# Tiles 0 to 2 of a mixing layer in one dense order, with buffers of their own

## The edit

- The spatial weights are turned right behind the first v products, ahead of tile 2's rows, and copied with another order of the loops; the scalar weights for the samples follow later in a step of their own.
- Tile 2's u is multiplied column block by column block instead of in two halves of the sum.
- ScalarE runs the gelus of all v ahead of those of u; tile 2's v, each tile's C, accumulators and v statistics have own buffers. Tile 1's C stands where tile 0's raw u was, in the place of the output weights, whose load now waits for tile 1's z as well.
- Tile 0's v is scaled with its gain by VectorE instead of GpSimd.
- TensorE, ScalarE, VectorE run tiles 0 to 2 in one new order, by blocks of four; the rows of tile 3 are turned behind tile 2's spatial product. The first row tiles of x are loaded ahead of six small loads.

```diff
--- before.py
+++ after.py
@@
     bF, _ = take("bF", 32, F32)
-    hb, _ = many("hb", 2, D, BF16)
+    hb, hb_off = many("hb", 2, D, BF16)
+    vg2 = [at("vg%d" % (4 + j), hb_off + 2048 * j, DA, F32) for j in range(2)]
     hT = [take("hT0", 8 * TILE, BF16)[0], take("hT1", 8 * (TILE + 18), BF16)[0], hT2]
@@
     zhist = at("zhist", f1Ts_off + 512, 128, F32)
+    stat6 = at("stat6", f1Ts_off, 144, F32)
     rsS, _ = take("rsS", 16, F32)
@@
     def vg_of(i, j):
-        return vgs[2 + j if i == 1 else j]
+        return vg2[j] if i == 2 else vgs[2 + j if i == 1 else j]
 
     def vn_flag(i):
-        return vnp_done if i < 3 else vn_done
+        return vnp_done if i in (1, 2) else vn_done
+
+    def cs_of(i, c):
+        return ur[0][:, c * TILE:(c + 1) * TILE] if i == 1 else Cs[c if i < 3 else c % 2]
+
+    def acc_of(i, c):
+        return acc[c if i < 3 else c % 2]
 
@@
     def v_stat(n):
-        c = 24 + n % 2 * 24
-        return [stat[:, c + 8 * q:c + 8 * q + 8] for q in range(3)]
+        t, c = (stat6, n * 24) if n < 6 else (stat, 24 + n % 2 * 24)
+        return [t[:, c + 8 * q:c + 8 * q + 8] for q in range(3)]
 
@@
 
+        def u_whole(i):
+            for c in range(4):
+                o = c % 2 * TILE
+                if o == 0:
+                    pair, before = banks.fixed(U_BANKS[i][c // 2], ur_done, (i, c // 2))
+                    pe.wait_ge(*before)
+                home["u", i, c] = pair[:, o:o + TILE]
+                ins = projection(pair, i, "u", c, o)
+                if o:
+                    ins.then_inc(*ps_u.up((i, c)))
+
         def v_open(i, j):
@@
             for half in range(2):
-                ps, before = banks.take(wmT_done, half)
+                ps, before = banks.fixed(3 + half, wmT_done, half)
                 home["wst", half] = ps
...
                 ins.then_inc(*ps_set.up(("wst", half)))
+
+        def first_weights():
             ps, before = banks.take(set_done, "scw")
@@
         v_open(0, 1)
+        spatial_setup()
         a_transposes(2, 0)
...
         ada_cols(0)
-        u_part(2, 0)
-        u_part(2, 1)
-        spatial_setup()
+        first_weights()
+        u_whole(2)
+        ada_cols(1)
         v_open(2, 0)
-        ada_cols(1)
+        bias_row_of_v()
         v_open(2, 1)
-        bias_row_of_v()
-        bias_cols("u")
         for i in range(3):
...
             v_close(i, 1)
-        banks.ring, banks.i = [0, 1, 2, 5], 0
+        bias_cols("u")
         bias_cols("C")
+        banks.ring, banks.i = [2, 5, 0, 6, 1, 7], 0
         for c in range(4):
             c_of(0, c)
+        c_of(1, 0)
+        c_of(1, 1)
         spatial(0, 0)
         spatial(0, 1)
-        banks.ring, banks.i = [1, 2, 5, 0, 6, 3, 4], 0
+        c_of(1, 2)
+        c_of(1, 3)
+        banks.ring, banks.i = [3, 4, 1, 7, 2, 5, 0, 6], 0
         bias_cols("h")
...
             h_of(0, c)
-        spatial(1, 0)
-        spatial(1, 1)
         bias_cols("B")
...
             b(0, c)
-        banks.ring, banks.i = [0, 1, 2, 3, 4, 5, 6], 0
+        spatial(1, 0)
+        spatial(1, 1)
+        for c in range(4):
+            h_of(1, c)
+        for c in range(4):
+            c_of(2, c)
+            b(1, c)
         sample_setup()
-        ch(1, 0)
-        ch(1, 1)
+        for c in range(4):
+            h_of(2, c)
         spatial(2, 0)
         spatial(2, 1)
-        b(1, 0)
-        ch(1, 2)
-        b(1, 1)
-        ch(1, 3)
-        b(1, 2)
-        b(1, 3)
+        a_transposes(3, 0)
+        a_transposes(3, 1)
         ada_cols(4)
-        ch(2, 0)
-        ch(2, 1)
-        b(2, 0)
-        a_transposes(3, 0)
-        ch(2, 2)
-        b(2, 1)
-        a_transposes(3, 1)
-        ch(2, 3)
-        b(2, 2)
+        for c in range(4):
+            b(2, c)
+        banks.ring, banks.i = [0, 1, 2, 3, 4, 5, 6], 0
         ada_cols(5)
-        b(2, 3)
         for i in range(3, NT):
@@
                 act.wait_ge(sq_done, ("A", i - 1, j))
+            if i == 3:
+                act.wait_ge(vnp_done, (2, j))
             if i > 2:
@@
             act.wait_ge(ps_set, ("wst", half))
-            eng.activation(out=wmT.rearrange("p h (t r) -> p r (h t)", r=8)[:, half * 4:half * 4 + 4, :],
-                           in_=home["wst", half].rearrange("p (r t) -> p r t", r=4), func=AF.Copy).then_inc(*wmT_done.up(half))
+            eng.activation(out=wmT.rearrange("p h (t r) -> p (h t) r", r=8)[:, :, half * 4:half * 4 + 4],
+                           in_=home["wst", half].rearrange("p (r t) -> p t r", r=4), func=AF.Copy).then_inc(*wmT_done.up(half))
 
@@
             act.wait_ge(ps_v, (i, j))
-            if i > 1:
-                before = 0 if i == 2 else i - 1
-                act.wait_ge(vn_flag(before), (before, j))
+            if i == 2:
+                act.wait_ge(ps_tr, ("A", 2, j))
+            elif i > 2:
+                before = 0 if i == 3 else i - 1
+                act.wait_ge(vn_done, (before, j))
             eng.activation(out=vg_of(i, j), in_=home["v", i, j], func=AF.Gelu_apprx_tanh).then_inc(*vg_done.up((i, j)))
@@
         def c_of(i, c):
-            s = c if i == 0 else c % 2
             act.wait_ge(ps_C, (i, c))
             act.wait_ge(bias_done, "C")
-            if i:
+            if i == 1:
+                act.wait_ge(u_done, (0, c))
+            elif i == 2:
+                act.wait_ge(z_done, (0, c))
+            elif i:
                 act.wait_ge(z_done, (i, c - 2) if c > 1 else (i - 1, c + 2))
...
             wide = i == 4
-            eng.activation(out=Cs[s], in_=ps[:, 0:TILE], func=AF.Identity,
+            eng.activation(out=cs_of(i, c), in_=ps[:, 0:TILE], func=AF.Identity,
                            bias=bA[:, 4 + c:5 + c]).then_inc(*C_done.up(("main", i, c) if wide else (i, c)))
...
         def tap0(i, c):
-            s = c if i == 0 else c % 2
             act.wait_ge(z_done, (i, c))
-            if i:
+            if i in (1, 2):
+                act.wait_ge(b_done, (i - 1, c))
+            elif i:
                 act.wait_ge(b_done, (i, c - 2) if c > 1 else (i - 1, c + 2))
-            eng.activation(out=acc[s], in_=z3[:, c, 0:TILE], func=AF.Copy,
+            eng.activation(out=acc_of(i, c), in_=z3[:, c, 0:TILE], func=AF.Copy,
                            scale=cst[:, C_CONV + c:C_CONV + c + 1]).then_inc(*tap0_done.up((i, c)))
@@
         a_squares(2, 1)
+        spatial_weights(0)
         a_h(2, 0)
         a_h(2, 1)
+        spatial_weights(1)
         for half in range(2):
             u_raw(2, half)
-        spatial_weights(0)
-        spatial_weights(1)
-        for i in range(3):
-            v(i, 0)
-            v(i, 1)
-            for c in range(4):
-                u(i, c)
-            if i == 0:
-                for c in range(4):
-                    c_of(0, c)
+        v(0, 0)
+        v(0, 1)
+        v(1, 0)
+        v(1, 1)
+        for c in range(4):
+            c_of(0, c)
+        v(2, 0)
+        v(2, 1)
+        for c in range(4):
+            u(0, c)
+        for c in range(4):
+            c_of(1, c)
+        for c in range(4):
+            u(1, c)
         for c in range(4):
             tap0(0, c)
-        ch(1, 0)
-        ch(1, 1)
+        for c in range(4):
+            u(2, c)
         a_squares(3, 0)
-        ch(1, 2)
+        for c in range(4):
+            tap0(1, c)
         a_squares(3, 1)
-        ch(1, 3)
-        ch(2, 0)
-        ch(2, 1)
+        for c in range(4):
+            c_of(2, c)
+        for c in range(4):
+            tap0(2, c)
         a_h(3, 0)
+        a_h(3, 1)
         a_squares(4, 0)
-        ch(2, 2)
-        a_h(3, 1)
         a_squares(4, 1)
-        ch(2, 3)
         for i in range(3, NT):
@@
             tt(v3, v3, rs.unsqueeze(2).broadcast_to([128, 8, 64]), ALU.mult).then_inc(*vn_done.up(("x", i, j)))
-            if i < 3:
+            if i in (1, 2):
                 return
             dve.wait_ge(vn_done, ("x", i, j))
-            dve.wait_ge(ps_sp, (i - 1, j))
+            if i:
+                dve.wait_ge(ps_sp, (i - 1, j))
+            else:
+                dve.wait_ge(g1_done, "gv")
             tt(vn[j], vg_of(i, j), gvB, ALU.mult).then_inc(*vn_done.up((i, j)))
@@
         def ch(i, c):
-            s = c if i == 0 else c % 2
             ps = home["h", i, c]
...
                 dve.wait_ge(z_done, ("hist", i))
-            stt(z3[:, c, 2:2 + TILE], ps[:, 0:TILE], bA[:, 8 + c:9 + c], Cs[s], ALU.add, ALU.mult).then_inc(*z_done.up((i, c)))
+            stt(z3[:, c, 2:2 + TILE], ps[:, 0:TILE], bA[:, 8 + c:9 + c], cs_of(i, c), ALU.add, ALU.mult).then_inc(*z_done.up((i, c)))
             if i == 4:
@@
         def b(i, c):
-            s = c if i == 0 else c % 2
+            t = acc_of(i, c)
             ps = home["B", i, c]
...
             w = C_CONV + 4 + c
-            stt(acc[s], z3[:, c, 1:1 + TILE], cst[:, w:w + 1], acc[s], ALU.mult, ALU.add).then_inc(*tap_done.up((1, i, c)))
```

(72 more changed lines are left out.)

## The computation

```python
def layer(x, c, conv_prev, ...):
    sh1, sc1, gt1, sh2, sc2, gt2 = split(silu(c) @ w_ada + b_ada, 6)
    h = rmsnorm(x, g_mix) * (1.0 + sc1) + sh1
    u, v, bg, cg, hin = split(h @ w_in)            # five groups of 512 columns
    u = gelu(u)
    v = rmsnorm(gelu(v).reshape(b, t, 8, 64), g_v) # per head
    a_out = u * (tril(w_s) @ v per chunk of 128 and head + b_s)
    b_out = bg * short_conv(cg * hin, conv_prev, w_conv)   # causal, width 3
    x = x + gt1 * (concat([a_out, b_out]) @ w_out)
    h2 = rmsnorm(x, g_ffn) * (1.0 + sc2) + sh2
    return x + gt2 * (square(relu(h2 @ w_ff1)) @ w_ff2)
# y = rmsnorm(layer(...), g_final); also the conv history and v of the sample tokens
```

## Baseline

| | before |
|---|---|
| median of 3 runs | 883.3 us (767.81 to 893.87) |
| the profiled execution | 768.81 us |
| its span on the slowest core | 766.8 us (cores: 761.7 to 766.8) |
| PE busy | 722.4 us (94%) |
| DVE busy | 369.9 us (48%) |
| ACT busy | 271.7 us (35%) |
| POOL busy | 151.6 us (20%) |
| DMA, mean over the span | 95 GB/s |

### Its profile

The page is one execution under the profiler, slowest core; times in us unless marked ns, Lnnn a source line. Parts: engine busy times, 40 slices in busy tenths (PEclk is TensorE's granted clock), DMA queues, the critical chain, the costliest instruction groups (busy, mean ns, idle before and its releaser), DMA issues.

```text
span 766.8 us, 15960 instructions; the slowest of 8 cores (761.7 to 766.8 us)
## 1 busy us (share of the span) xinstructions
PE 722.4 (94%) x5775; PEld 497.7 (65%) x5775; DVE 369.9 (48%) x799; ACT 271.7 (35%) x573; POOL 151.6 (20%) x161
## 2 busy tenths in 40 slices
PE   2788879999999998999999999999999999999996
PEld 1655567757576775854884774874864865855854
DVE  0322767776757656541644434533543533534523
ACT  3535525333334332531450450440540531521511
POOL 4222711645363352210020000000000000000000
PEclk9898789999999999999999999999999999999999
DMA  9999997967989739960301201201201211201001
GB/s 154 209 184 156 229 172 98 176 141 181 158 171 149 156 57 159 180 105 0 110 4 55 86 3 55 84 1 56 83 1 56 83 9 48 83 16 41 29 1 56
DMA packets 55010, 72.76 MB, mean 95 GB/s; under 512 B 14468, under 2 KB 42886, under 8 KB 54934
## 3 DMA queue, kind: packets, MB, share of 16 engines
q0 software_dynamic: 32320, 36.70, 34.0%
q1 hardware_dynamic: 22614, 35.04, 14.5%
HBM read 90.46 MB, written 14.86 MB: 137 GB/s over the span
## 4 chain that ended last, share of the span: by engine, by line
PE 90%; DMA 3%; DVE 2%; issue 2%; ACT 2%; POOL 1%; DVEq 0%; POOLq 0%; ACTq 0%
PE ps L726 29%; PE ps L734 25%; PE ps L444 13%; PE ps L571 7%; PE ps L758 4%; DMA ada<-w_ada 3%; PE ps L495 2%; PE ps L463 1%; PE ps L382 1%; PE ps L475 1%; PE ps L671 1%; PE ps L415 1%; PE ps L404 1%; PE ps L556 1%; DVE acc L1170 1%
## 5 line engine op out<-in xcount | busy, mean ns | idle before, releaser
L726 PE MATMUL ps<-hT,wff 128*128 128x256 bf16 (+1 forms) x2048 | 230.2, 275 | 3.0 <-DVE tmpy L1167 1.7
L726 PEld LDWEIGHTS ps<-hT,wff 128*128 128x128 bf16 x2048 | 200.5, 98 | 31.7 <-issue 3.8
L734 PE MATMUL ps<-wff,f1T 128*128 128x512 bf16 (+1 forms) x928 | 194.6, 372 | 0.0
L1797 POOL TENSOR_TENSOR stat<-stat,mhalf 128x1 f32<-128x1 f32 (+1 forms) x64 | 57.2, 896 | 538.9 <-DVE stat L1173 538.7
L1031 ACT ACTIVATE rr<-ps,bF 128x256 f32<-128x256 f32 x256 | 117.4, 472 | 111.6 <-PE ps L726 65.6
L734 PEld LDWEIGHTS ps<-wff,f1T 128*128 128x128 bf16 x928 | 90.8, 98 | 101.4
L1167 DVE TENSOR_TENSOR f1T<-rr 128x256 bf16<-128x256 f32 x256 | 106.6, 425 | 77.9 <-ACT rr L1031 77.2
L1167 DVE TENSOR_TENSOR tmpy<-ps,gt1B 128x512 f32<-128x512 f32 (+1 forms) x33 | 22.3, 675 | 129.2 <-PE ps L734 109.4
L1042 ACT ACTIVATE tmpA<-X 128x1024 f32<-128x1024 f32 x14 | 14.8, 1057 | 153.8 <-DVE X L1167 153.8
L1826 POOL TENSOR_TENSOR X<-tmpx,X 128x512 f32<-128x512 f32 x32 | 41.9, 1320 | 23.7 <-DVE tmpx L1167 23.7
L1170 DVE SCALAR_TENSOR_TENSOR hb<-X,stat,g1B 128x1024 bf16<-128x1024 f32 x28 | 37.4, 1352 | 1.6 <-POOL stat L1797 1.6
(11 more groups left out here) (205 smaller groups left out, 668.7 us busy)
## 6 DMA issues: line engine op xcount, KB each, us to landing
wff<-w_ff POOLq DMA_DIRECT2D x16, 1024.0 KB, 19.7
ada<-w_ada POOLq DMA_DIRECT2D x12, 1024.0 KB, 19.4
X<-x_p SPq DMA_DIRECT2D x16, 512.0 KB, 9.7
y_p<-X SPq DMA_DIRECT2D x14, 512.0 KB, 2.9
x_scr<-X SPq DMA_DIRECT2D x12, 512.0 KB, 5.8
X<-x_scr SPq DMA_DIRECT2D x12, 512.0 KB, 3.9
wout<-w_out POOLq DMA_DIRECT2D x2, 1024.0 KB, 15.3
win_u<-w_in POOLq DMA_DIRECT2D x2, 512.0 KB, 21.6
```

The source lines that it names most:

```text
L726: ins = eng.matmul(ps[:, 0:w], lhsT=wff1[p][:, k, o:o + 128], rhs=h[:, k, 0:w], start=(k == 0), stop=(k == 7))
L734: ins = eng.matmul(ps[:, 0:w], lhsT=f1T[:, k, rows(j)], rhs=wff2[:, k, lo:lo + w], start=(k == 0), stop=(k == 31))
L1797: return eng.tensor_tensor(out=out, in0=in_, in1=mhalf[:, 0:n], op=ALU.pow)
```

## Timing with the edit

Run time went down by 1.2%.

| | before | changed |
|---|---|---|
| ratio to the kernel before | 1 | 0.988 [0.9868, 0.9892] |
| runs | 767.81 and 769.3 us | 759.65 us median (759.46 to 761.11) |
| span, slowest core | 766.8 us | 757.6 us |
| first product of tile 3 (that core) | 129.03 us | 119.00 us |
| output projection of tile 0 begins | 139.81 us | 130.54 us |

The change gains 1.2%, about 9.2 us. All of it lies ahead of 131 us: from the output projection of tile 0 on, the changed kernel stays 9.2 to 9.3 us ahead.

The account below looks back on a forecast made before the run. It took tiles 0 to 2 as bound by TensorE's waits for its neighbours and the clock after them: 10.5 + 2.8 + 3, about 16 us, less 4 of new waits, gives 12 off 768.8: 757 us, range 748 to 766.

Parts of the forecast that it names:

- The waits that go: Tiles 0 to 2: TensorE's waits for turned spatial weights (2.6 us), tile 0's gating (3.8) and last B product (4.1), 10.5 us.
- The clock: Tiles 0 to 2: products slowed by the clock after waits; 2.8 us on tile 0's C, an estimated 3 us elsewhere.
- What is given back: Tiles 0 to 2: 4 us of new TensorE waits, as tile 2's banks come free by VectorE's order.
- The rival that stayed hidden: Tile 3: late output and modulation weights make TensorE stand, kernel near 775 us; slower by over 2% given 0.06.
- the ceiling of 16 us: Tiles 0 to 2: most the change could gain, 10.5 us of waits + 2.8 + 3 of slow products, about 16 us.

## Review

### Why the prediction was right in the main and wrong in two terms

**The main cause.** The change gained about 9 us (ratio 0.988) because TensorE no longer stood 10.5 us for three neighbours in tiles 0 to 2 and the products behind two of these pauses ran faster; new waits for VectorE, 6.9 us, took a part of it back. At tile 3's first product the changed kernel is 10.0 us ahead (119.00 us for 129.03): 3.6 us up to the first C product, about what the waits for the weights and for v's bias row had taken (3.4 us), 1.0 us because 7.9 us of waits behind it became 6.9, and 5.4 us of faster products. Behind the last wait 0.8 us is lost again. The prediction had 12 us off 768.8, 757 us; the changed kernel took 759.65.

**The waits that go: right.** The prediction took 2.6, 3.8 and 4.1 us from the list of TensorE's waits, and none of them is in the changed kernel's list. A fourth of 0.8 us, for the bias row of v, went as well. For the first of them one statement of the change is enough: with only the loops of the weights' copy exchanged in the kernel before, the ratio was 0.9949 [0.9927, 0.997], and with the weights moved ahead besides it was 0.9947 [0.9924, 0.9969]. The copy of two halves took 1.08 us instead of 4.70. That statement alone is worth about 4 us. If the parts add up, which no run of the changed kernel with the old copy shows, about 5 us are left for the dense order.

**The clock: the sum about right, its terms not.** The prediction blamed the slow products on the waits ahead of them and put 2.8 us on tile 0's C and an estimated 3 us on the products behind the other two waits. Between the first C product and tile 3's first product, with the waits taken out, the same products took 42.4 us instead of 47.8, 5.4 us less, with a granted clock of 1.00 and 0.94 in place of 0.82 and 0.84 between 80 and 120 us. But C gave back only about 1.1 us of its 2.8. Its 48 products took 7.07 us, where they took 5.40 on three other cores of the same run. TensorE had not waited since 45.28 us, and what ran just ahead of C were 64 products of two columns each, for the samples. In the kernel before, the 32 C products took 3.65 us on four other cores, although TensorE had waited the same 2.6 to 2.7 us for the weights there. So that wait by itself does not make C slow, and without it C was slow all the same; what lets the clock fall there no run shows. The products behind the other two waits made up for it, with about 4 us instead of 3: in the kernel before, the 32 h products of tile 0 took 5.39 us, where 32 take 3.65 at a granted clock of 1.00, and the first blocks of eight of tile 1 started 1.7 us apart instead of 0.87. That the sum fits is in part luck.

**What is given back: the step that failed.** The prediction took 4 us of new waits for VectorE, since its work fills the shorter stage. They were 6.9 us, and the largest, 4.15 us, had another reason. Behind tile 2's last B products the change starts the rotation of the PSUM banks anew at bank 0. That bank holds the very last B product, and VectorE reads it last, at 117.9 us. So a set of modulation products that needs nothing of tile 2 waited for the end of VectorE's queue, and tile 3's products behind it, in TensorE's order, waited too. With a free bank given to that set, tile 3 began 3.8 us earlier, with VectorE as full as before. The other new waits, 2.7 us, do depend on how much VectorE has to do: where 12 of its products were left out, they fell to 0.7 us, the wait for the bank to 1.4 us, and the kernel took 754.94 us.

**The rival that stayed hidden.** As the strongest way to a slower kernel the prediction named the later loads of the output and modulation weights. They were indeed late: GpSimd takes them in its order behind tile 3's row statistics, and issued them at 103.7 to 105.5 us, where it was 95.8 to 97.6 before. The DMA share between 100 and 110 us was 0.42. In the changed kernel no wait shows it, for TensorE, held up at the bank, came to the products that need these weights only when they were there. With the bank alone freed, TensorE stood 2.87 us for them, and the kernel took 758.86 us, hardly less. With the loads alone put ahead it took 759.91 us, no gain. With both it took 753.92 us, ratio 0.9795 [0.9774, 0.9817], some 15 us less than the kernel before. So about 6 us were held back by these two side effects together, and a gain close to the ceiling of 16 us that the prediction drew from waits and clock was there to be had. It is close in size and not term by term: 2.7 us of waits for VectorE remain in that kernel, and C still took 7.07 us there.

What stays open: which share of the dense order's 5 us is the order of TensorE and which the buffers, and what the earlier load of x is worth; no run parts them. The 2.3 and 0.4 us that VectorE's order cost in the middle of the stage were not taken away alone.

### What to carry to other kernels

When an order is made denser, look at every instruction that follows the dense stretch and ask what its bank or buffer last held: a rotation that starts anew can tie a product that needs nothing to the slowest reader of all. A wait that vanishes without a gain in time may have uncovered a second one of nearly the same length, as the bank and the late loads did here, so take both away before judging either, and look for holes in the DMA share where loads sit behind other work in the issuing engine's order. Before putting slow products down to a wait ahead of them, look for a core on which the wait stands and the products run fast. And look at the length of the instruction that is waited for before moving it: here exchanging two loops of a copy brought as much alone as together with the new place.

### What the runs showed of the hardware

ScalarE's copy of 128x512 elements from PSUM took 2.43 to 2.78 us where its bf16 writes lay eight elements apart, and 0.60 us where it wrote four neighbours and then skipped four, although the faster copy reads PSUM with a stride of 128 elements. The Trainium skill, page "SBUF — State Buffer", section "Door 1: The DMA port swizzle", says that SBUF has lines of 16 bytes and that an access that crosses to a new line each time pays for it; eight bf16 elements are 16 bytes, and the trace agrees: the copy whose every write met a new line was four times as long. Two patterns alone do not show the size of a line. The Trainium skill ties the rule there to probes on GpSimd; here it is seen on ScalarE.
